# Column parts for all norms but the last two, three low parts made by GpSimd, and uneven modulation quarters

## What was changed

The first norm and the border's latent norm now work in column parts as the others do. At the border `own_sum` adds the second norm's own sum within the second part, and the context's root moves ahead. In seven norms (`WITH_POOL`) the second part's chunks 1, 3 and 5 are scaled into the SBUF scratch, shifted there and copied to the high part by ScalarE, and their low parts are made by GpSimd. In layer 1 the quarters take 16, 12, 12 and 8 modulation tiles instead of 12 each, and only the first 16 are multiplied with the context condition. The rest of the diff renumbers waits and calls.

```diff
-PAIRED, SINGLE = (1, 2, 3, 6, 8), (7, 9)
+PAIRED, SINGLE = (1, 2, 3, 4, 6, 8), (7, 9)
+
+
+WITH_POOL = (0, 1, 2, 3, 6, 7, 8)
+POOL_LOWS = (1, 3, 5)
+OWN_LOWS = tuple(k for k in range(KD) if k not in POOL_LOWS)
 
 
 MOD_GROUP = 2 * KD
 MOD_RING = 2
 MOD_IN, MOD_OUT = [16, 0], [8, 0]
-MOD_QUARTER = [14, 12]
+MOD_QUARTERS = [(14, 14, 14, 14), (16, 12, 12, 8)]
+GAINED = 4
...
+        def out_at(v, p=0):
+
+            return 8 * (norms_before(v) + p) - pool_at(v)
+
+        def pool_at(v):
+            return len(POOL_LOWS) * sum(x < v for x in WITH_POOL)
+
+        def side_slot(cols, k):
+
+            s0, s1 = parts(cols)[1]
+            return tmp2[:, k // 2 % 2, s0:s1]
...
+        def by_pool(v, p, k):
+            return p == 1 and v in WITH_POOL and k in POOL_LOWS
+
+        def own_no(v, p, k):
+            return OWN_LOWS.index(k) if p and v in WITH_POOL else k
+
+        def part_slot(v, cols, p, k):
+
+            if by_pool(v, p, k):
+                return side_slot(cols, k)
+            return bank(6 + own_no(v, p, k) % 2, c1=w(parts(cols)[p]))
...
+            def part_lows(v, cols):
+
+                s0, s1 = parts(cols)[1]
+                for k in POOL_LOWS:
+                    pool.wait_ge(norm_hi, 8 * (norms_before(v) + 1) + k + 1)
+                    nc.gpsimd.tensor_tensor(lo3[:, k, s0:s1], side_slot(cols, k), hi3[:, k, s0:s1].bitcast(F32),
+                                            ALU.subtract).then_inc(pool_out, 1)
+
+            def lows(n0, n1):
+
+                for n, v, cols in ((N_IN[0] + IN_TILES + OUT_TILES, 1, ALL), (N_IN[1], 2, ALL),
+                                   (N_IN[1] + IN_TILES + OUT_TILES, 3, LAT), (N_FFN[0], 6, LAT),
+                                   (N_SGU, 7, LAT), (N_FFN[1], 8, LAT)):
+                    if n0 < n + 2 <= n1:
+                        w_lows(n0, n + 2)
+                        part_lows(v, cols)
+                        n0 = n + 2
+                w_lows(n0, n1)
...
+            def part_square_gained(k, seg):
+
+                act.wait_ge(sq_gain_added, k - 2)
+                x = slice(seg[0] - NC_, seg[1] - NC_)
+                nc.scalar.activation(gained[:, k % 2, x], res3[:, k, seg[0]:seg[1]], ACT.Square,
+                                     scale=coef[:, 32 + k:33 + k]).then_inc(sq_gain, 1)
 
             def part_hi(v, cols, p, shifts, k0, k1):
 
                 s0, s1 = parts(cols)[p]
                 for k in range(k0, k1):
                     act.wait_ge(scaled, 8 * (norms_before(v) + p) + k + 1)
-                    nc.scalar.activation(hi3[:, k, s0:s1], part_slot(cols, p, k), ACT.Identity,
-                                         bias=shifts(k, condition_of(cols, p))).then_inc(norm_hi, 1)
+                    x, b = part_slot(v, cols, p, k), shifts(k, condition_of(cols, p))
+                    if by_pool(v, p, k):
+                        chain.mark(nc.scalar.activation(x, x, ACT.Identity, bias=b))
+                        chain.wait()
+                        nc.scalar.activation(hi3[:, k, s0:s1], x, ACT.Copy).then_inc(norm_hi, 1)
...
+            part_root(0, ALL, 0)
+            part_root(0, ALL, 1)
...
+            first, second = parts(LAT)
+            for i in range(2):
+                act.wait_ge(part_added, parts_before(GAINED) + i + 1)
+                part_square_gained(6 + i, first)
+            ahead(n0 - 2)
+            act.wait_ge(drained[(t2 - 2) % 2], (t2 - 2) // 2 + 1)
+            part_square_gained(6, second)
+            part_root(GAINED, LAT, 0)
+            part_hi(GAINED, LAT, 0, shift2, 0, 2)
+            ahead(n0 - 1)
+            act.wait_ge(drained[(t2 - 1) % 2], (t2 - 1) // 2 + 1)
+            part_square_gained(7, second)
+            part_hi(GAINED, LAT, 0, shift2, 2, 5)
+            square(GAINED, 6, LAT)
+            part_hi(GAINED, LAT, 0, shift2, 5, KD)
+            part_root(GAINED, LAT, 1)
+            part_hi(GAINED, LAT, 1, shift2, 0, 2)
+            square(GAINED, 7, LAT)
+            part_hi(GAINED, LAT, 1, shift2, 2, KD)
...
+            def chunk_ready(v, p, k):
+
+                if by_pool(v, p, k):
+                    pe.wait_ge(pool_out, pool_at(v) + POOL_LOWS.index(k) + 1)
+                else:
+                    pe.wait_ge(norm_out, out_at(v, p) + own_no(v, p, k) + 1)
...
+            def own_sum():
+
+
+                pe.wait_ge(sq_added, adds_before(GAINED) + 5)
+                pe.matmul(bank(0), ones[:, :], rstd[:, NC_:T], start=True, stop=False)
+                for k in (6, 7):
+                    pe.wait_ge(sq_ready, square_no(GAINED, k))
+                    mm = pe.matmul(bank(0), ones[:, :], tmp2[:, k % 2, NC_:T], start=False, stop=k == 7)
+                mm.then_inc(sum_ready, 1)
...
+                parted_pair(n0, t0, ALL, v)
...
-            pair(n0, t2, (LAT, LAT), lambda k: pe.wait_ge(norm_out, 8 * norms_before(4) + k + 1))
+            parted_pair(n0, t2, LAT, GAINED)
...
+                    own = not by_pool(v, p, k)
+                    if own and (p or k >= 2):
+                        dve.wait_ge(norm_out, out_at(v, p) + own_no(v, p, k) - 1)
+                    elif k == POOL_LOWS[-1]:
+                        dve.wait_ge(pool_out, pool_at(v) + 1)
                     nc.vector.scalar_tensor_tensor(
-                        part_slot(cols, p, k), res3[:, k, s0:s1], gains(k, which), part_of_sum(cols, p),
+                        part_slot(v, cols, p, k), res3[:, k, s0:s1], gains(k, which), part_of_sum(cols, p),
                         ALU.mult, ALU.mult).then_inc(scaled, 1)
-                    if k:
+                    if k and not by_pool(v, p, k - 1):
...
+                per = counts[1]
+                def quarter(i, first, count, both_, last_one=False):
+                    half[1] = i * per if both_ else None
...
+                    quarter(0, m0, counts[0], True)
+                with dve.Fori(layer, QUARTERS - 1) as i:
+                    quarter(i, m0 + counts[0] - per, per, not layer)
+                if not layer:
+                    half[0] = half0
+                quarter(QUARTERS - 1, m0 + counts[0] - per, counts[3], not layer, last_one=True)
...
-            norm(4, LAT, border_gain, border_shift)
...
```

More of the change, by code:

```diff
@@ L252, in norms_before @@
         def norms_before(v):
-            return v + sum(x < v for x in PAIRED + SINGLE)
+            return v + sum(x < v for x in (0,) + PAIRED + SINGLE)
         def adds_before(v):
             return 5 * sq(v) + (2 if v else 0)
+        def out_at(v, p=0):
[5 more added lines that the diff above has]
+            return tmp2[:, k // 2 % 2, s0:s1]
         def parts_before(v):
@@ L594, in _, with quarter @@
                 n1 = n0 + IN_TILES + OUT_TILES
-                per = MOD_QUARTER[layer]
-                def quarter(i):
+                counts = MOD_QUARTERS[layer]
+                def quarter(i, m, per):
                     for j in range(MLP_STEPS):
@@ L600, in quarter @@
                         if j < per:
[L601 to L605, removed]
+                            m_step(m + j, i * counts[1])
+                quarter(0, m0, counts[0])
+                with sp.Fori(1, QUARTERS - 1) as i:
+                    quarter(i, m0 + counts[0] - counts[1], counts[1])
+                quarter(QUARTERS - 1, m0 + counts[0] - counts[1], counts[3])
+                m0 += sum(counts)
                 if layer == 0:
@@ L683, in _ @@
                 w_low(n, n, False)
+            part_lows(0, ALL)
             n = 2
@@ L687, in _ @@
                 end = N_IN[layer] + IN_TILES + 2
-                w_lows(n, end)
+                lows(n, end)
                 n = end
@@ L694, in _ @@
                     tap(layer, k)
-            w_lows(n, N_TILES)
+            lows(n, N_TILES)
         @block.scalar
@@ L746, in square_gained, with shifted @@
                                      ACT.Square, scale=coef[:, 32 + k:33 + k]).then_inc(sq_gain, 1)
[L748 to L757, removed]
+            def shifted(cols, shifts, k0=0, k1=KD):
                 segs = both(cols)
@@ L775, in part_root @@
                 act.wait_ge(sum_ready, norms_before(v) + p + 1)
-                chain.mark(nc.scalar.activation(x, x, ACT.Ln, bias=tiny[:, 0:1], scale=1.0 / D))
+                eps = tiny[:, int(v == GAINED):int(v == GAINED) + 1]
+                chain.mark(nc.scalar.activation(x, x, ACT.Ln, bias=eps, scale=1.0 / D))
                 chain.wait()
                 nc.scalar.activation(x, x, ACT.Exp, scale=-0.5).then_inc(rstd_ready, 1)
+            def part_square_gained(k, seg):
[3 more added lines that the diff above has]
+                                     scale=coef[:, 32 + k:33 + k]).then_inc(sq_gain, 1)
             def part_hi(v, cols, p, shifts, k0, k1):
@@ L848, in _ @@
                 if not layer:
-                    shifted(ALL, lambda k, which: M(layer, 0, k, which))
+                    for p in range(2):
+                        part_hi(0, ALL, p, lambda k, which: M(0, 0, k, which), 0, KD)
```

(133 more changed lines are left out.)

47 lines of the change are left out of this document (13 added, 34 removed).

## The program it belongs to

```python
def rms_norm(x, g):
    y = x * rsqrt(mean(x ** 2, axis=-1) + EPS)
    return y * g

def modulate(h, shift, scale):
    return h * (1 + scale) + shift
...
    m = silu(c) @ w_mod[l] + b_mod[l]          # 6 vectors of 1024; a second set from c_ctx for the context
    h = modulate(rms_norm(x, norm_g[l]), sh1, sc1)
    x = x + g1 * (mixer(h) @ w_o[l])
    h = modulate(rms_norm(x, norm2_g[l]), sh2, sc2)
    x = x + g2 * mlp(h)
...
x = first_block(...)                            # ends with rms_norm(x, final_norm_g)
return second_block(x, ...)                     # begins with modulate(rms_norm(x, mix_norm[0]), sh1, sc1)
```

## The kernel as it stood

| what | value |
|---|---|
| time, median of 3 runs | 2862.61 us (2860.85 to 2864.79) |
| time of the profiled execution | 2860.66 us |
| its span | 2858.9 us |
| TensorE matmul busy | 2749.6 us (96%) |
| VectorE, ScalarE, GpSimd busy | 1693.3, 1108.4, 1123.5 us |
| L642, low part of a weight tile on GpSimd | x346, mean 2510 ns |
| L2212, product with the context condition | x128, mean 1451 ns |
| L2217, product with the latent condition | x176, mean 1642 ns |

### Profiler output for the unedited kernel

How to read it: one execution, slowest core, us unless ns; L and a number is a source line. 1 busy time by engine, 2 the same in 40 slices (tenths; PEclk the granted TensorE clock), 3 DMA queues, 4 the chain that set the end, 5 groups by cost and what they waited for, 6 DMA issues and landing times.

```text
span 2858.9 us, 39941 instructions
## 1 busy us (share of the span) xinstructions
PE 2749.6 (96%) x14626; PEld 2217.2 (78%) x14626; DVE 1693.3 (59%) x2428; ACT 1108.4 (39%) x1815; POOL 1123.5 (39%) x533
## 2 busy tenths in 40 slices
PE   6999899999999999999999999899999999999998
PEld 3855688888888756788887688668888888888887
DVE  4978676564646577486678654856634643533133
ACT  4346533121222436542223523664433444443242
POOL 1399323333332277144444321003444434344443
PEclk8999999999999999999999999999999999999999
DMA  7600043333333320034454221003544532233332
GB/s 286 208 6 1 1 148 118 109 127 114 122 118 119 110 96 1 31 133 162 162 191 148 95 67 38 1 10 102 203 150 147 183 113 88 83 94 96 96 96 81
DMA packets 83492, 303.81 MB, mean 106 GB/s; under 512 B 9120, under 2 KB 12704, under 8 KB 82464
## 3 DMA queue, kind: packets, MB, share of 16 engines
q1 hardware_dynamic: 83072, 298.43, 30.8%
q10 hardware_dynamic: 288, 3.55, 0.3%
HBM read 299.84 MB, written 2.10 MB: 106 GB/s over the span
## 4 chain that ended last, share of the span: by engine, by line
PE 55%; DVE 6%; ACT 2%; issue 2%; POOL 0%; DVEq 0%; ACTq 0%; POOLq 0%
PE psum L1954 15%; PE psum L1751 10%; PE psum L1352 9%; PE psum L1975 8%; PE psum L1391 2%; PE psum L1829 1%; PE psum L1442 1%; PE psum L1610 1%; DVE psum L2112 1%; DVE in_lo L2105 1%; PE psum L1850 1%; DVE tiny L2620 1%; PE psum L1671 1%; DVE hidden_lo L2482 1%; PE psum L1657 1%
## 5 line engine op out<-in xcount | busy, mean ns | idle before, releaser
L642 POOL TENSOR_TENSOR w_lo<-w_raw,w_hi 128x1024 fp32r<-128x1024 f32 x346 | 868.3, 2510 | 1700.4 <-ACT w_hi L708 1700.2
L708 ACT ACTIVATE w_hi<-w_raw 128x1024 fp32r<-128x1024 f32 x346 | 366.9, 1060 | 1226.3 <-PE psum L1751 542.3
L2217 DVE CUSTOM_DVE_ANT_0 mod_w<-mod_w,conditions 128x1024 f32<-128x1024 f32 x176 | 287.4, 1642 | 4.4
L2198 DVE SCALAR_TENSOR_TENSOR residual<-psum,modulation,residual 128x512 f32<-128x512 f32 (+1 forms) x152 | 101.1, 684 | 316.6 <-PE psum L1975 143.3
L1954 PE MATMUL psum<-in_hi,w_hi 128*128 128x512 f32 x672 | 262.6, 391 | 4.4 <-DVE small_w L2704 2.5
L1954 PE MATMUL psum<-in_lo,w_hi 128*128 128x512 f32 x672 | 262.3, 390 | 0.0
L1954 PE MATMUL psum<-in_hi,w_lo 128*128 128x512 f32 x672 | 262.1, 390 | 0.0
L1751 PE MATMUL psum<-hidden_hi,w_hi 128*128 128x256 f32 (+1 forms) x736 | 223.1, 356 | 2.6 <-DVE hidden_lo L2482 2.2
L1751 PE MATMUL psum<-hidden_lo,w_hi 128*128 128x256 f32 (+1 forms) x736 | 222.2, 355 | 0.0
L1751 PE MATMUL psum<-hidden_hi,w_lo 128*128 128x256 f32 (+1 forms) x736 | 222.2, 355 | 0.0
L1751 PE MATMUL psum<-in_hi,w_hi 128*128 128x256 f32 (+1 forms) x720 | 215.5, 354 | 2.2 <-POOL w_lo L642 2.2
(11 more groups left out here) (330 smaller groups left out, 5778.1 us busy)
## 6 DMA issues: line engine op xcount, KB each, us to landing
w_raw<-stream_dram SPq DMA_DIRECT2D x346, 512.0 KB, 4.2
mod_w<-mods_dram SPq DMA_DIRECT2D x176, 512.0 KB, 3.7
mixer_space<-first_mods_dram SPq DMA_DIRECT2D x12, 512.0 KB, 14.5
small_w<-small_w_dram SPq DMA_DIRECT2D x2, 2048.0 KB, 13.1
in_hi_space<-dft_x_dram SPq DMA_DIRECT2D x2, 2048.0 KB, 8.8
residual<-tokens_dram ACTq DMA_DIRECT2D x1, 3072.0 KB, 10.6
in_lo_space<-first_mods_dram SPq DMA_DIRECT2D x4, 512.0 KB, 16.0
conditions<-conditions_dram SPq DMA_DIRECT2D x2, 1024.0 KB, 11.4
```

Source lines behind the costliest of these rows:

```text
L642: nc.gpsimd.tensor_tensor(wlo[:, (j % 2) * 1024:(j % 2 + 1) * 1024], raw3[:, j, :], whi[:, (j % 2) * 1024:(j % 2 + 1) * 1024].bitcast(F32) ...
L708: nc.scalar.activation(whi[:, (j % 2) * 1024:(j % 2 + 1) * 1024], raw3[:, j, :], ACT.Copy).then_inc(hi_ready, 1)
L2198: last = nc.vector.scalar_tensor_tensor(res3[:, m, s0:s1], bank(2 * (t % 2) + b, c1=s1 - s0), M(block_, chunk, m, 1 - b), res3[:, m, s0:s1 ...
L2217: nc.vector.tensor_tensor_reduce(w_tile, w_tile, cvec[:, 0:D], 1.0, 0.0, ALU.mult, ALU.add, dots[:, q:q + 1]).then_inc(mod_done, 1)
```

## Forecast, written ahead of the run

The matrix engine, 96% busy, was taken to bound the kernel. Border 3.5, start 4, quarters 2 and low parts 4.5 summed to 14 us saved, 2849 us, 8 in 10 between 2841 and 2857.

## Measured

The edit hardly moved the run time (-0.2%).

| | before | after |
|---|---|---|
| median (lowest to highest), 20 executions each | 2862.43 us (2858.88 to 2873.48) | 2860.48 us (2846.48 to 2862.20) |
| ratio after / before | | 0.998, 95% interval 0.9971 to 0.9989 |
| profiled execution, its span | 2860.66, 2858.9 us | 2860.61, 2858.8 us |
| TensorE, VectorE, ScalarE, GpSimd busy | 2749.6, 1693.3, 1108.4, 1123.5 us | 2755.0, 1624.5, 1121.6, 1142.0 us |
| L2212 before, the product with the context condition | x128 | x96 |

2849 was forecast, with 2841 to 2857. The measured gain is 2 us, and the median lies outside the range. But the times after fall into two groups: 4 of 20 executions took 2846.48 to 2850.07, the other 16 took 2857.94 to 2862.20, and none lies between. The profiled execution is one of the 16.

A forecast was written before the change was run, and what follows sets the result against it.

The forecast's parts named there:

- 96% busy, so only its gaps can be won: Whole kernel: the matrix engine bounds it at 96% busy, so a change can only win its gaps.
- Start: First norm: context part through PSUM lets the matrix engine start near 39.2 instead of 43.1 us; 4 us saved.
- Low parts by GpSimd: Six norms besides the first: three low parts per second part leave the vector engine; 0.75 us each, 4.5 saved.
- The rival that the forecast named: Seven norms: GpSimd's lows lock the vector engine, 3 us lost each, near 2868 us; slower was given 0.04.
- Quarters: 1247.5 to 1591.1 us: dropping 32 context products and moving tiles out of the last quarter saves perhaps 2 us.
- Border: Into block 2: 36.4 us now, column parts as in the existing 31.9 us stretch, some 3 more; 3.5 us saved.

## Looking back

### Why the prediction was wrong

The forecast was 14 us less, 2849; the median fell by 2, to 2860.48. The step that failed is one that the prediction took for granted: that outside the norms TensorE goes on as before, "96% busy, so only its gaps can be won". The change did take about 10 us out of the gaps. But the stretch without gaps changed too. In layer 0, 74 weight tiles alternate matmuls of 256 and 512 columns, and a chunk of six such matmuls runs at one of two even paces, 1.04 or 1.06 us. The kernel before went at 1.04 in its profile, the changed one at 1.06, and the MLP of layer 0 alone took 509.2 us, not 499.6. The main cause of the measured outcome is this pace: the changed kernel run again once fell on 1.04 in that MLP, 499.6 us, and took 2845.63 us in all; its 32 executions fall into a group of 8 from 2845.63 to 2852.18 and one of 24 from 2857.93 to 2862.36. The median lies in the second; the kernel before's, in the first measurement, lies in its own faster group (18 of 20 under 2865). So the 2 us compare slow pace with fast pace. Fast group beside fast group and slow beside slow, on one chip, the change is worth 15 and 14 us (2862.9 to 2847.7, 2872.7 to 2858.9). With the three matmuls of 256 columns put ahead of the three of 512, in both kernels, the two groups vanish, and the change is worth 10.3 us (2866.31 to 2855.97).

Part of the difference between 15 and 10.3 us is TensorE's clock. The mean granted clock of the 35 executions of the kernel before was 0.992, of the changed kernel's 12 beside them 0.994: over 2860 us these 0.002 are 5.7 us of TensorE's work at most. In the new order both kernels had 0.993. Why the clocks differ in the one order and not in the other isn't shown.

The Trainium skill, "TensorE: Matmul & The Clock Gate", section "Back-to-back issue gap", says that the spacing of matmuls in a stream of weight loads and matmuls is set by both, pipelined. Here the same matmuls and weight loads took 1.04 or 1.06 us in turn and 1.05 in the new order, which fits it; but no run separates the weight loads' share, or shows which weight load meets which matmul in the slower rhythm.

What stays open is the choice. The slower pace came in 24 of 32 executions of the changed kernel and in 2 of 20 (2867.88 and 2873.48) and then 15 of 35 and 9 of 22 of the kernel before, counted by their groups of times. With GpSimd's low parts taken out it was 10 of 12, with the first norm put back 9 of 12, so neither alone brings it about; what else does, or how much the chip has a part in it, wasn't found. For the kernel before the slower pace is inferred from its times, since it was profiled at 1.04 only.

The terms of the sum, one by one:

- Start, 4 us forecast: 2.7 us measured (26.1 to 23.4 us from the first weight split to the third). The first matmul came 3.7 us earlier, but the tiles then went at VectorE's pace. With the first norm put back on whole rows the kernel lost 3.5 us in its slower group. The forecast itself counted 4 us less a little for that pace, and still took 4.
- Low parts by GpSimd, 4.5 us forecast for six norms: 8 us measured in all seven by taking them out, 1.2 of it in the first norm, where it is part of the 2.7 above. The rival that the forecast named, GpSimd locking VectorE out for its own length, didn't come. VectorE's scaling into SBUF took 0.47 us beside GpSimd and 0.47 alone. The Trainium skill, "GPSIMD Engine Reference", section "Key points", names contention for VectorE instructions with two SBUF inputs; the traces agree: this scaling reads the root from PSUM, while the border's low part in the kernel before, all of it in SBUF, took 2.62 us beside a GpSimd operation of 2.72, and 0.75 alone:

```profile
1598.26 2.72 POOL L642 TENSOR_TENSOR w_lo<-w_raw,w_hi 128x1024 fp32r<-128x1024 f32 x1 [8.93 <-ACT w_hi L708]
1598.91 2.62 DVE L2070 SCALAR_TENSOR_TENSOR in_lo<-scratch,modulation,in_hi 128x512 fp32r<-128x512 f32 x1
...
1602.24 0.75 DVE L2070 SCALAR_TENSOR_TENSOR in_lo<-scratch,modulation,in_hi 128x512 fp32r<-128x512 f32 x1
```

- Quarters, 2 us forecast: the last quarter fell from 37.2 to 33.4 us, by 3.9. About 1.7 of it is the clock: the kernel before had a stretch at the lower level there, as a row below shows. That leaves 2.2. But the stretch goes with the kernel: both profiles without the change have it in this quarter (37.2 and 37.3 us), and none of the six with the change (33.4 in each).
- Border, 3.5 us forecast: 0.1 to 0.7 us measured (38.0 to 37.9 between splits; 36.4 to 35.7 from the last two tiles to the next). This is the term that was mis-sized most. The forecast set the new border at norm 3's 31.9 us, 3 more for the sums of two norms, and 2 less because the first part's chain no longer waits for the last tile. (Its "about 2" before these last 2 is 36.4 less 34.9, 1.5.) The 3 were right: from VectorE's last low part to the next tile it is 7.7 us (1597.99 to 1605.71), where norm 3 before needed 4.4 (1243.07 to 1247.50). The 2 didn't come: from the last two output tiles to that low part it is 28.0 us (1570.01 to 1597.99), and at norm 3 before it was 27.5 (1215.61 to 1243.07). The chain of waits of the changed kernel shows what the 7.7 us are:

```profile
1570.01 8.64 PE psum L1495 x72
...
1596.50 1.13 PE psum L1534 x2
1597.62 1.73 PE psum L1537 x4
1599.38 0.70 ACT small_w L1156
1600.10 0.64 ACT small_w L1158
1601.29 0.91 ACT in_hi L803 x2
1602.20 0.95 ACT w_hi L758
1603.31 2.36 POOL w_lo L672
1605.71 5.74 PE psum L1406 x24
```

ScalarE ran its work in the order of its program. Ahead of the split of the third tile's weights (L758) the change puts the root of the second norm (L1156, L1158), which waits for `own_sum` (L1534, L1537), and two chunks of the context's norm (L803). Putting the split ahead of the root wasn't tried. The last low parts, of norm 3 before and of this border:

```profile
1242.59 0.48 DVE L2105 SCALAR_TENSOR_TENSOR in_lo<-psum,modulation,in_hi 128x256 fp32r<-128x256 f32 x1 [0.15 <-ACT in_hi L785]
```

```profile
1597.51 0.48 DVE L2155 SCALAR_TENSOR_TENSOR in_lo<-psum,modulation,in_hi 128x256 fp32r<-128x256 f32 x1 [0.15 <-ACT in_hi L838]
```

The kernel before in its last quarter and in its border, and the last quarter in the faster execution of the changed kernel (stretches: us, then busy time of each engine, granted clock, DMA share, GB/s):

```profile
1549.00:1555.00 6.00, 5.52 (x17) 4.15 (x18) 5.89 (x12) 1.86 (x3) 1.62 (x1) 0.72 0.66 195
...
1600.00:1606.00 6.00, 3.98 (x10) 2.38 (x10) 5.86 (x8) 3.18 (x7) 0.98 (x1) 0.72 0.28 87
```

```profile
1538.00:1544.00 6.00, 5.84 (x25) 4.24 (x24) 5.75 (x9) 2.00 (x3) 2.18 (x2) 1.00 0.42 163
```

A granted clock of 0.72 over 6 us is 3.4 us at the lower level, 1.2 GHz, and the rest at 2.4; it costs up to 1.7 us of TensorE's work. Both of these dips of the kernel before stand in or right behind stretches where TensorE waited for VectorE or for the norm. The changed kernel has dips of its own: behind norm 3 its first profile shows 0.72 from 1254 to 1260 and took 25.5 us there, and its second shows the full clock and took 23.9; four of the six profiles with the change have that dip. Such dips differ in number and place even from one execution to the next of one kernel, so the difference of two single profiles isn't the edit's alone: between the two traces at the faster MLP pace it is 15 us, between the medians of the two kernels in the new order 10.3.

The single terms (2.7, 6.8 for the six later norms, 3.9 and 0.1 to 0.7) add up to about 14, as forecast, where the medians in the new order give 10.3. The dip behind norm 3 may be part of the difference; the rest isn't resolved. That the sum comes out near the forecast is in part luck: the low parts and the last quarter gave more than was forecast, and the border and the start gave less.

### What to carry to other kernels

When the busiest engine's steady stretch is a regular interleaving of matmuls of two sizes, measure its period in the profile of each kernel (start of the first matmul of a chunk to the next), before reading gains off its gaps: 0.02 us a chunk made 9.6 us in one MLP here, more than the 8 that GpSimd's low parts gave in seven norms. Look at all times and not only at the median; here two groups that don't overlap were two paces, and an order of the same matmuls that left one group told what the change is worth. Look at the mean granted clock of both kernels, too: 0.992 beside 0.994 was up to 5.7 us here. The chain of the border suggests, untested, that a root which only later work needs belongs behind the weight split that the next tile waits for.

### What the runs showed of the hardware that was not expected

- The same twelve instructions, a weight load and a matmul each for 256 and 512 columns in turn, run at 1.04 or 1.06 us with no idle time shown, at the full clock. In the MLP the pace was settled in the first chunk and held for 60 tiles; elsewhere it changed behind a wait, or behind four other matmuls put in between (at 78 us: 1.04 ahead of them, 1.06 behind); within one execution the output tiles went at 1.06 and the MLP at 1.04. Three and three instead of in turn gave 1.05 in both profiles and a spread of 5 us instead of 15 to 18.
- With the root in PSUM, VectorE's scaling of 256 columns from SBUF into SBUF took 0.47 us beside a GpSimd operation on SBUF, and 0.47 alone. With all operands in SBUF an operation of 512 columns that took 0.75 alone took 2.62 beside one.
